# Gated DeltaNet mixer: the triangular inverse with its second factor transposed from the first, and its two heads half a level apart

**Trace summary.** The page is one execution under the profiler, slowest core; times in us unless marked ns, Lnnn a source line. Parts: engine busy times, 40 slices in busy tenths (PEclk is TensorE's granted clock), DMA queues, the critical chain, the costliest instruction groups (busy, mean ns, idle before and its releaser), DMA issues.

```text
span 3763.3 us, 56314 instructions
## 1 busy us (share of the span) xinstructions
PE 3483.8 (93%) x23339; PEld 3372.6 (90%) x23339; DVE 2151.3 (57%) x4475; ACT 830.3 (22%) x1753; POOL 840.4 (22%) x773
## 2 busy tenths in 40 slices
PE   6999999999999999998799999996579899999998
PEld 5989898999989898987799999995479799999997
DVE  5666768586766666775656765745622433333434
ACT  3333233323232332323001001001210200000001
POOL 2202020202020111201232322322323133333331
PEclk8999999999999999999899999998689899999999
DMA  2111111111111111110112222224821011111111
GB/s 94 47 36 47 40 42 38 53 37 47 33 50 41 47 44 44 41 34 24 36 53 82 69 77 82 64 74 145 233 55 45 28 49 49 46 45 51 46 45 63
DMA packets 106413, 214.19 MB, mean 57 GB/s; under 512 B 24240, under 2 KB 58416, under 8 KB 105136
## 3 DMA queue, kind: packets, MB, share of 16 engines
q1 hardware_dynamic: 77536, 169.20, 14.4%
q10 hardware_dynamic: 28624, 41.38, 3.4%
HBM read 169.47 MB, written 41.07 MB: 56 GB/s over the span
## 4 chain that ended last, share of the span: by engine, by line
PE 75%; DVE 19%; issue 2%; DMA 2%; ACT 1%; SPq 1%; POOL 0%; POOLq 0%; DVEq 0%; ACTq 0%
PE ps L215 23%; PE ps L585 15%; PE ps L1275 12%; PE ps L744 4%; PE ps L662 4%; PE ps L740 3%; PE ps L730 3%; PE ps L231 1%; DVE dwork L1202 1%; PE ps L637 1%; PE ps L292 1%; DVE S L1094 1%; DMA uu<-keep_u 1%; DVE n_r L1529 1%; PE ps L597 1%
## 5 line engine op out<-in xcount | busy, mean ns | idle before, releaser
L215 PE MATMUL ps<-hhi,whi 128*128 128x344 f32 x2424 | 778.8, 321 | 20.1 <-DVE hlo L1739 16.2
L215 PE MATMUL ps<-hhi,wlo 128*128 128x344 f32 x2424 | 776.1, 320 | 0.0
L215 PE MATMUL ps<-hlo,whi 128*128 128x344 f32 x2424 | 775.2, 320 | 0.0
L2004 POOL TENSOR_TENSOR wtick<-wtick 128x1 f32<-128x1 f32 x213 | 43.5, 204 | 2727.3 <-PE ps L215 828.9
L2007 POOL TENSOR_TENSOR wlo<-wraw,whi 128x1024 fp32r<-128x1024 f32 x213 | 529.9, 2488 | 17.1
L215 PEld LDWEIGHTS ps<-hhi,whi 128*128 128x128 f32 x2424 | 457.4, 189 | 22.8 <-issue 17.9
L215 PEld LDWEIGHTS ps<-hhi,wlo 128*128 128x128 f32 x2424 | 457.0, 189 | 0.0
L215 PEld LDWEIGHTS ps<-hlo,whi 128*128 128x128 f32 x2424 | 456.7, 188 | 0.1
L1364 DVE TENSOR_TENSOR ab<-ps,sg 128x344 f32<-128x344 f32 x132 | 68.2, 516 | 600.4 <-PE ps L215 583.5
L585 PE MATMUL ps<-hhi,whi 128*128 128x344 f32 x1152 | 387.1, 336 | 1.8 <-DVE dwork L952 1.8
L1275 PE MATMUL ps<-ahi,whi 128*128 128x344 f32 x1056 | 343.0, 325 | 33.5 <-DVE ab L1364 26.7
(11 more groups left out here) (345 smaller groups left out, 6226.3 us busy)
## 6 DMA issues: line engine op xcount, KB each, us to landing
wraw<-in_w SPq DMA_DIRECT2D x213, 512.0 KB, 3.5
dwork<-keep_rows SPq DMA_DIRECT2D x64, 256.0 KB, 3.2
tab<-keep_tab SPq DMA_DIRECT2D x8, 1088.0 KB, 6.5
S<-in_sin ACTq DMA_DIRECT2D x16, 512.0 KB, 3.7
out_sout<-S ACTq DMA_DIRECT2D x16, 512.0 KB, 2.7
keep_u<-hs SPq DMA_DIRECT2D x8, 580.0 KB, 3.0
uu<-keep_u SPq DMA_DIRECT2D x8, 580.0 KB, 7.8
keep_tab<-cp ACTq DMA_DIRECT2D x8, 576.0 KB, 6.5
```

Of the source, the lines that this page charges most:

```text
L215: ins = nc.tensor.matmul(out, w, r[:, kt, blk(n)], start=k == 0, stop=k == 3 * KT - 1)
```

**Starting point.**

- time, median of 3 runs: 3763.41 us (3760.9 to 3765.36)
- the profiled execution's own time: 3765.0 us
- its span in the profile: 3763.3 us
- TensorE (PE) busy: 3483.8 us, 93% of the span
- VectorE (DVE) busy: 2151.3 us, 57%
- ScalarE (ACT) busy: 830.3 us, 22%
- chain of work that ended last: PE 75%, DVE 19%, issue 2%
- lines of the levels in that chain: L744 4%, L740 3%, L730 3%

**Reference program.**

```python
def gated_delta_chunked(q, k, v, beta, g, s0):
    ...
    lmat = jnp.where(strict, jnp.einsum('nbhid,nbhjd->nbhij', kb, kc) * decay, 0.0)
    eye = jnp.eye(C, dtype=q.dtype)
    rhs = jnp.concatenate([kb * jnp.exp(gc)[..., None], vc * bc[..., None]], axis=-1)
    sol = lax.linalg.triangular_solve(eye + lmat, rhs, left_side=True, lower=True, unit_diagonal=True)
    ...
    def step(S, xs):
        v_new = u_i - jnp.einsum('bhck,bhkv->bhcv', w_i, S)
        ...
```

**Modification.** TT is no longer kept by a product and a sum of its own: after each of the first five levels Y itself is transposed on TensorE, and ScalarE copies the transposes to TT. The level is cut by value head into `step_p`, `step_y` and `step_t`, each on two matrices, and head 1 runs half a level behind head 0. Product, sum and transpose of one head share one bank (0 or 1), and bank 2 joins the banks for other work. VectorE masks and adds by heads, and does the other work of both slots of a level in one stretch.

```diff
@@ mix_pe
-            free = {4: 0, 5: 0, 6: 0, 7: 0}
+            free = {2: 0, 4: 0, 5: 0, 6: 0, 7: 0}
...
+            def step_p(i, q, l, h):
+                g = f"{i}.{q}."
+                p.after("DVE", g + f"NM{l}.{h}")
+                p.after("ACT", g + f"T{l - 1}.{h}")
+                b = use(h, "ACT", g + f"P{l}.{h}")
+                for c in range(QCH):
+                    j = 2 * h + c
+                    ins = nc.tensor.matmul(ps[:, b, c * P:(c + 1) * P], NM[:, j], TT_[:, j], start=True, stop=True)
+                p.go(ins, g + f"P{l}.{h}")
+
+            def step_y(i, q, l, h):
+                g = f"{i}.{q}."
+                p.after("ACT", g + f"P{l}.{h}")
+                p.after("DVE", g + f"Y{l - 1}.{h}")
+                b = use(h, "DVE", g + f"Y{l}.{h}")
+                for c in range(QCH):
+                    j = 2 * h + c
+                    ins = nc.tensor.matmul(ps[:, b, 256 + c * P:256 + (c + 1) * P], PP[:, j], YY[q % 2][:, j], start=True, stop=True)
+                p.go(ins, g + f"PY{l}.{h}")
+
+            def step_t(i, q, l, h):
+                g = f"{i}.{q}."
+                p.after("DVE", g + f"Y{l}.{h}")
+                b = use(h, "ACT", g + f"T{l}.{h}")
+                for c in range(QCH):
+                    ins = nc.tensor.transpose(ps[:, b, c * P:(c + 1) * P], YY[q % 2][:, 2 * h + c], ident[:, :])
+                p.go(ins, g + f"Tt{l}.{h}")
+
             def levels(i, q):
...
                 for l in range(1, 7):
+                    step_p(i, q, l, 0)
                     slot(i, q, 2 * (l - 1))
...
+                    if l > 1:
+                        step_y(i, q, l - 1, 1)
+                    elif q:
+                        step_y(i, q - 1, 6, 1)
+                    step_y(i, q, l, 0)
+                    if l > 1:
+                        step_t(i, q, l - 1, 1)
                     slot(i, q, 2 * (l - 1) + 1)
...
-                            for c in range(QCH):
-                                j = 2 * h + c
-                                ins = nc.tensor.matmul(ps[:, b, 256 + c * P:256 + (c + 1) * P], Y[:, j], PP[:, j], start=True, stop=True)
-                            p.go(ins, gq + f"TP{l}.{h}")
-                    b = use(2, "DVE", gq + f"Y{l}")
...
+                    if l < 6:
+                        step_t(i, q, l, 0)
+                    step_p(i, q, l, 1)
+                if q == NQ - 1:
+                    step_y(i, q, 6, 1)
@@ mix_act
...
                     for l in range(1, 7):
+                        drain_p(i, q, l, 0)
                         slot(i, q, 2 * (l - 1))
...
+                        if l > 1:
+                            drain_t(i, q, l - 1, 1)
                         slot(i, q, 2 * (l - 1) + 1)
+                        if l < 6:
+                            drain_t(i, q, l, 0)
+                        elif q + 1 < NQ:
+                            first_t(i, q + 1, 0)
+                        drain_p(i, q, l, 1)
                     if q + 1 < NQ:
-                        first_t(i, q + 1)
+                        first_t(i, q + 1, 1)
@@ mix_dve
-                v.go(V.tensor_tensor(NM, DEC[q % 2], lev[:, 1 + l].unsqueeze(1).to_broadcast([P, 4, P]), ALU.mult), g + f"NM{l}")
+                v.go(V.tensor_tensor(NM[:, hh], DEC[q % 2][:, hh], lev[:, 1 + l].unsqueeze(1).to_broadcast([P, 2, P]), ALU.mult), g + f"NM{l}.{h}")
...
+            def add_y(i, q, l, h):
+                g = f"{i}.{q}."
+                Y = YY[q % 2][:, 2 * h:2 * h + 2]
+                v.after("PE", g + f"PY{l}.{h}")
+                v.go(V.tensor_tensor(Y, pairs(ps[:, h, 256:512]), Y, ALU.add), g + f"Y{l}.{h}")
...
                     for l in range(1, 7):
-                        slot(i, q, 2 * (l - 1))
...
-                                v.go(V.tensor_tensor(TT_[:, hh], pairs(ps[:, h, 256:512]), TT_[:, hh], ALU.add), gq + f"T{l}.{h}")
-                        v.after("PE", gq + f"PY{l}")
-                        v.go(V.tensor_tensor(Y, ps[:, 2, :].rearrange("p (j n) -> p j n", n=P), Y, ALU.add), gq + f"Y{l}")
-                        slot(i, q, 2 * (l - 1) + 1)
+                        s = 2 * (l - 1)
+                        next_mask(i, q, l, 0)
+                        if q and s in CHAIN_SUMS:
+                            chain(i, q - 1, CHAIN_SUMS[s])
+                        if l > 1:
+                            add_y(i, q, l - 1, 1)
+                        elif q:
+                            add_y(i, q - 1, 6, 1)
+                        add_y(i, q, l, 0)
+                        slot(i, q, s)
+                        slot(i, q, s + 1)
+                        next_mask(i, q, l, 1)
+                    if q == NQ - 1:
+                        add_y(i, q, 6, 1)
```

More of the change, by code:

```diff
@@ L499, in dec_row @@
                     if i_ or q >= 2:
-                        sp.after("DVE", f"{i_}.{q - 2}.NM6" if q >= 2 else f"{i_ - 1}.{q + 2}.NM6")
+                        sp.after("DVE", f"{i_}.{q - 2}.NM6.1" if q >= 2 else f"{i_ - 1}.{q + 2}.NM6.1")
                     sp.e.dma_start(f4(DEC[q % 2]), row_of(0, i_, q)).then_inc(dec_in[q % 2], 16)
@@ L617, in first_t @@
                 p.after("DVE", g + "Y0")
-                b = bank("ACT", g + "T0")
+                b = bank("ACT", g + "T0.1")
+                plan[("bank", p.pfx + g + "T0")] = b
                 for j in range(4):
@@ L633, in chain @@
                 elif k % 4 == 1:
-                    p.after("DVE", g + "Y6")
+                    p.after("DVE", g + "Y6.1")
                     b = use(3, "ACT", g + f"vn{c}")
@@ L719, in levels @@
             def levels(i, q):
-                gq = f"{i}.{q}."
-                Y = YY[q % 2]
                 for l in range(1, 7):
+                    step_p(i, q, l, 0)
                     slot(i, q, 2 * (l - 1))
[L724 to L727, removed]
-                        for c in range(QCH):
-                            j = 2 * h + c
-                            ins = nc.tensor.matmul(ps[:, b, c * P:(c + 1) * P], NM[:, j], TT_[:, j], start=True, stop=True)
-                        p.go(ins, gq + f"P{l}.{h}")
-                    slot(i, q, 2 * (l - 1) + 1)
[L733 to L739, removed]
-                                ins = nc.tensor.matmul(ps[:, b, 256 + c * P:256 + (c + 1) * P], Y[:, j], PP[:, j], start=True, stop=True)
-                            p.go(ins, gq + f"TP{l}.{h}")
-                    b = use(2, "DVE", gq + f"Y{l}")
-                    for j in range(4):
-                        ins = nc.tensor.matmul(ps[:, b, j * P:(j + 1) * P], PP[:, j], Y[:, j], start=True, stop=True)
-                    p.go(ins, gq + f"PY{l}")
@@ L825, in decay, with first_t @@
                 a.go(A.activation(f4(DEC[q % 2]), f4(DEC[q % 2]), AF.Exp), g + "expd")
-            def first_t(i, q):
+            def first_t(i, q, h):
                 g = f"{i}.{q}."
                 a.after("PE", g + "T0t")
-                a.go(A.activation(f4(TT_), ps[:, a.bank(g + "T0"), :], AF.Copy), g + "T0")
+                a.go(A.activation(f4(TT_[:, 2 * h:2 * h + 2]), ps[:, a.bank(g + "T0"), 256 * h:256 * (h + 1)], AF.Copy), g + f"T0.{h}")
             def chain(i, q, k):
@@ L872, in slot, with drain_p, drain_t @@
                     A.dma_start(dr["sout"][i, :, B * h:B * (h + 1)], S0[:, :, :]).then_inc(out_state, 16)
+            def drain_p(i, q, l, h):
+                g = f"{i}.{q}."
+                a.after("PE", g + f"P{l}.{h}")
+                a.go(A.activation(f4(PP[:, 2 * h:2 * h + 2]), ps[:, h, 0:256], AF.Copy), g + f"P{l}.{h}")
+            def drain_t(i, q, l, h):
+                g = f"{i}.{q}."
+                a.after("PE", g + f"Tt{l}.{h}")
+                a.go(A.activation(f4(TT_[:, 2 * h:2 * h + 2]), ps[:, h, 0:256], AF.Copy), g + f"T{l}.{h}")
             def state_out(i):
@@ L915, in mix_act @@
                         if t == 1 and n == 1:
-                            first_t(i, 0)
+                            for h in range(2):
+                                first_t(i, 0, h)
                 A.preload_act_table_set(LOGEXP)
                 for q in range(NQ):
-                    gq = f"{i}.{q}."
                     for l in range(1, 7):
+                        drain_p(i, q, l, 0)
                         slot(i, q, 2 * (l - 1))
[L922 to L926, removed]
-                        slot(i, q, 2 * (l - 1) + 1)
+                        if l > 1:
+                            drain_t(i, q, l - 1, 1)
+                        slot(i, q, 2 * (l - 1) + 1)
+                        if l < 6:
[3 more added lines that the diff above has]
+                        drain_p(i, q, l, 1)
                     if q + 1 < NQ:
-                        first_t(i, q + 1)
+                        first_t(i, q + 1, 1)
             e = HQK - 1
@@ L1042, in first_y @@
                 v.after("DVE", g + "Y0a")
-                v.go(V.tensor_tensor(Y, Y, ident[:, :].unsqueeze(1).to_broadcast([P, 4, P]), ALU.add), g + "Y0")
```

(34 more changed lines are left out.)

**Outcome.** The kernel now needs 2.1% more time.

The changed kernel takes 3841.99 us (median of 4 runs, 3838.2 to 3843.9) against 3764.39 us, a ratio of 1.0207 with a 95% interval of 1.0191 to 1.0224: 78 us slower, where 48 us faster was forecast. The profiled execution took 3840.45 us, its span is 3838.7 us.

What follows compares the result with a forecast made beforehand. The prediction took TensorE to bound the levels, with VectorE close behind. From 3764.39 us it took 73 us of saved work less about 25 us of new waits, a gain of 48: 3715 us, range 3675 to 3765.

Steps and rivals of the forecast that it cites:

- The work saved: TensorE, first five levels: a transpose replaces one float32 product per matrix, 0.115 us less for each of 640, 73 us.
- The hand-offs: Two places per level where one half step, 0.53 us, covers a 0.65 to 0.75 us round trip: 16 to 32 us lost.
- The slots fill TensorE's queue on both sides of a step: TensorE's queue in the levels: because the slots fill it, nearly all of the 73 us saved is on the path.
- VectorE, lighter, would be late less often: VectorE loses a sum of two times 0.40 us in five levels of six; may return a few us, left out.
- The way to a slower time that was named: VectorE holds up head 1's sum, TensorE waits 0.6 us in 160 levels: 96 us, about 3786; slower at all had 0.15.

**Why the prediction was wrong.**

The prediction took 73 us of TensorE work out, put about 25 us of new waits against it, and came to 3715 us; the kernel took 3842 us against 3764. **The main cause of the loss is the two hand-offs that the change adds to every level and that too little work covers on TensorE: the factor Y must be added on VectorE before it is transposed, and the transposes copied on ScalarE before the next product.** With both waits taken away by other operands, so that the levels no longer compute the inverse, the same instructions took 3715.4 us, 141 us less than with the waits (3856.4 us; in both the transposes have a PSUM bank apart, which by itself does not help); these 141 us hold some waits for late sums too. With the waits and the result kept and only half a piece of the output projection put behind each hand-off, 55 of the 78 us came back, while the long waits for late sums stayed.

- *The work saved, 0.115 us for each of 640 products, 73 us.* This step was right. Without waits the transposes of a level take 0.22 and 0.26 us in the trace, and the product they replace took 0.94 us before: 0.46 us a level, 74 us in 160 levels. The kernel with neither wait is 51 us faster than before, and not 73, as its levels and slots still wait for about 107 us against 86 before; 42 of the 107 are for late sums and for its bank for the transposes.
- *The hand-offs, "0.1 to 0.2 us together in each of 160 levels".* This is the step that failed. The prediction had the round trip itself right, 0.65 to 0.75 us against 0.75 in the trace, from the first load of the half step that covers it to the load that waits. With its own cover of 0.53 us the two differences together are already 0.24 to 0.44 us, and it wrote down half of that. The cover is smaller besides: 0.53 us is how long the four loads of a half step are busy, but where nothing waits the next step's loads begin 0.45 us after the first of them. So each of the two places loses 0.30 us, though the trace shows waits of 0.26 and 0.22. That is 0.60 us in a plain level, and the smaller work gives only 0.46 of it back: such a level takes 4.71 us where it took 4.57 before. Over 160 levels the hand-offs cost 96 us, an estimate from those places, against 16 to 32 in the sum.
- *The slots fill TensorE's queue on both sides of a step.* The slots, which hold other work between the halves of a level, do so between other steps; at these two places no slot stands, only a half step of the other head. Running the heads half a level apart covers the hand-offs by 0.45 us only.
- *VectorE, lighter, would be late less often.* Its busy time fell from 2151 to 2093 us, but its late work only moved: before, it held up the state chain and the transposes that begin a quad for some 56 us, and after, 33 waits of the transposes for late sums take 62 us.
- *The way to a slower time that was named, VectorE doing both slots in one stretch.* It put 96 us on waits for the sum of head 1, and the trace shows 99 us of such waits; but 34 of these are short ones, which are the bare round trip, and the waits for the copy, 54 us, are not in its price, so its 3786 us falls 56 short. Sums do come late, but the new order is not the cause: with the two slots split around the sums as before, the kernel took 3880.5 us, 38 us more.
- *Not in the sum: the clock.* Summed over stretches of 5 us of the mixer up to the last dense projection, the granted clock cost about 7 us before and 26 after, an estimate from the windows view, and 8 in the kernel with neither wait. With half a piece behind each hand-off, where the long waits for late sums stay, it still cost about 28, and with the two slots split around the sums, where these waits grew, 42. So some 19 of the 78 us are the clock, and they go with the long waits for late sums and not with the short ones: a second, smaller cause, and about as much as the 19 us that the kernel with half a piece behind each hand-off still loses against the kernel before.

Work, hand-offs and clock, -74 + 96 + 19, give 41 of the 78 us. Copies that ScalarE makes late, 20 us, and the waits of the products for Y on ScalarE, 16 us where they were 8 before, add 28; the late sums wait about as long as VectorE's late work did before. The last 9 us are not accounted for, which is within what these estimates can tell.

The Trainium skill, TensorE: Matmul & The Clock Gate, Step-by-step: what each phase is for, says that TensorE pulls the loads of the next weights ahead of matmuls in flight. The trace agrees: in the kernel with half a piece behind each hand-off, the piece's loads begin 0.45 us after those of the product P ahead of them, while P's matmuls run on until 0.72 us; where the next loads wait for the copy, they begin after 0.75 us.

**What to carry to other kernels.**

A step that hands its result to another engine and gets it back needs other work behind it for the whole round trip; here that was 0.75 us, with a copy or sum of 256 columns on the other engine. Before a change trades work on the bound engine for one more hand-off, take the difference of round trip and cover at each place and multiply it by the number of places, and only then set it against the work saved: here 0.60 us a level against 0.46. Measure the cover from the step's first load to the next step's first load where nothing waits (here 0.45 us), and not by how long its loads are busy (0.53). Where the cover is short, look for independent work that can be cut and moved behind the hand-off before giving up the smaller work.

**What the runs showed of the hardware.**

Transposes instead of products did not lower TensorE's clock by themselves, but gaps did. In three stretches of 5 us of the changed kernel (the columns are the stretch, its length, the busy us of PE, PEld, DVE, ACT and POOL with their counts, the granted clock, the DMA share and GB/s), TensorE is busy, then half idle while it waits for a late sum, and then runs with a mean granted clock of 0.66, so for some two thirds of that stretch at the lower level of 1.2 GHz:

```profile
1040.00:1045.00 5.00, 4.90 (x40) 4.33 (x38) 2.90 (x8) 2.31 (x6) 0.00 (x0) 1.00 0.15 52
1045.00:1050.00 5.00, 2.83 (x24) 2.64 (x24) 4.33 (x12) 1.73 (x4) 0.00 (x0) 1.00 0.10 37
1050.00:1055.00 5.00, 5.00 (x29) 4.89 (x27) 1.73 (x5) 1.45 (x5) 0.00 (x0) 0.66 0.06 20
```

With the same transposes and neither wait the clock lost about as little as before the change (8 and 7 us, estimates from the windows view). And PE's busy time, 17 us longer than before with 640 records fewer, hid the waits; the weight loads showed them, 99 us for the sum and 54 us for the copy, and still by 0.04 to 0.08 us too little for each short one, as the loads of a half step are busy for 0.53 us while the next loads can begin after 0.45.
